# The gates' second half as seven products of quarters, and one product moved to its regular place

### What does this kernel compute?

```python
# h: residual stream, 256 tokens x 1024; all float32
k, v, f = split(rmsnorm(h, kv_norm) @ kv_w)        # K, v: 1024 columns each, f: 16
c = cumsum(log_sigmoid(f + kv_b_f))
q, og = split(rmsnorm(h, fox_norm) @ w_in, [1024]) # queries and gates, 1024 each
for each of 16 heads:                              # width 64, causal
    o = softmax(mask(q @ k.T / 8 + c_i - c_j)) @ v
h = h + (o * sigmoid(og)) @ w_out
h = h + hier_moe(rmsnorm(h, ffn_norm))             # 32 experts, top 2 of a group
```

### Which lines change?

`g1` joins the list of pieces that are done by seven products. Its last three products (C1, C2, C3) now stand among the first three heads, where g0's stood; g0's move into the regular alternation. The plain computation of g1 after head 2, and VectorE's `take_gate`, go away; ScalarE's four sigmoids stand one head later, each pair behind the scaling of its piece. ScalarE's `finish` of q1 moves from behind head 0's exponential into the loop of pieces. K1's A1 moves from before the forget gates to behind K0's B2. The ring place that holds the source sums (FOX_BASE + 8) is given free by g1's C3.

```diff
-SEVEN = ["K0", "K1", "v0", "v1", "q0", "q1", "g0"]
+FOX_ORDER = ["K0", "K1", "v0", "v1", "q0", "q1", "g0", "g1"]
...
-PIECE_JOB.update({FOX_BASE + 8: "g0C3", FOX_BASE + FOX_AT["g1"]: "f_g3", FOX_BASE + FOX_AT["y1"]: "f_y11"})
+PIECE_JOB.update({FOX_BASE + 8: "g1C3", FOX_BASE + FOX_AT["y1"]: "f_y11"})
...
             product("K0", "A1")
             pe.wait_ge(main[0].h_added, ROUNDS * QUARTERS + START)
-            product("K1", "A1")
...
             product("K0", "B2")
-            for j in range(1, len(SEVEN)):
+            for i, j in zip(FOX_ORDER, FOX_ORDER[1:]):
...
-                if j > 1:
-                    product(SEVEN[j], "A1")
-                product(SEVEN[j - 1], "C1")
-                product(SEVEN[j], "B1")
+                product(j, "A1")
+                product(i, "C1")
+                product(j, "B1")
...
             for i in range(FH + 4):
-                if i == EARLY:
-                    down_cols(["f_g2", "f_g3"], FOX_BASE + FOX_AT["g1"], foxT)
...
                 if i < EARLY:
-                    product(SEVEN[-1], f"C{i + 1}")
+                    product(FOX_ORDER[-1], f"C{i + 1}")
...
             def gate_f(i):
-                if i < 2:
-                    act.wait_ge(sem("scaled"), 5)
-                else:
-                    await_evacuated(act, f"f_g{i}")
+                act.wait_ge(sem("scaled"), 5 + i // 2)
                 gs = gT_f[:, 2 * i:2 * i + 2, :]
                 a.activation(gs, gs, ACT.Sigmoid).then_inc(sem("gate_done"), 1)
...
-                if i == 0:
-                    finish(SEVEN[-2])
-                if i == EARLY - 1:
-                    gate_f(0)
-                    gate_f(1)
-                    gate_f(2)
-                    gate_f(3)
+                if i == EARLY:
+                    for n in range(4):
+                        gate_f(n)
...
-                if i == EARLY:
-                    take_gate(2)
-                    take_gate(3)
```

More of the change, by code:

```diff
@@ L93, in sums_order @@
     order = ["T1K0", "S3k", "S1k", "S2k", "S4k", "T1K1"]
-    for j in range(1, len(SEVEN)):
-        i = SEVEN[j - 1]
+    for j in range(1, len(FOX_ORDER)):
+        i = FOX_ORDER[j - 1]
         order += ["T2" + i, "T3" + i, "T4" + i]
-        if j + 1 < len(SEVEN):
-            order.append("T1" + SEVEN[j + 1])
+        if j + 1 < len(FOX_ORDER):
+            order.append("T1" + FOX_ORDER[j + 1])
         order += {2: ["S1f", "S2f"], 3: ["S3f", "S4f"]}.get(j, [])
-    last = SEVEN[-1]
+    last = FOX_ORDER[-1]
     return order + ["T2" + last, "T3" + last, "T4" + last]
@@ L131, in bank_jobs, with product @@
     products = 0
-    def product(j, key):
+    def product(p, key, banks=(6, 1, 2, 3, 5, 7)):
         nonlocal products
-        add([SEVEN[j] + key], [(6, 1, 2, 3, 5, 7)[products % 6]])
+        add([p + key], [banks[products % len(banks)]])
         products += 1
-    for j, key in ((0, "A1"), (1, "A1"), (0, "B1"), (0, "A2"), (0, "B2")):
-        product(j, key)
+    for key in ("A1", "B1", "A2", "B2"):
+        product(FOX_ORDER[0], key)
     add(["f_f", "f_rb", "f_c"], [4, 0, 0])
-    for j in range(1, len(SEVEN)):
-        if j > 1:
-            product(j, "A1")
-        for n, key in ((j - 1, "C1"), (j, "B1"), (j - 1, "C2"), (j, "A2"), (j - 1, "C3"), (j, "B2")):
-            product(n, key)
+    for i, j in zip(FOX_ORDER, FOX_ORDER[1:]):
+        for p, key in ((j, "A1"), (i, "C1"), (j, "B1"), (i, "C2"), (j, "A2"), (i, "C3"), (j, "B2")):
+            product(p, key)
     for i in range(FH + 4):
@@ L148, in bank_jobs @@
             for n in range(3):
-                product(len(SEVEN) - 1, f"C{n + 1}")
-            add(["f_g2", "f_g3"], [5, 6])
+                product(FOX_ORDER[-1], f"C{n + 1}")
         if i < FH:
@@ L169 @@
 PIECE_JOB = {0: "g_q1", 1: "g_k1", 2: "g_v01", 3: "g_v11", 4: "g_r01", 5: "g_r11", 7: "g_y11"}
-PIECE_JOB.update({FOX_BASE + FOX_AT[n]: n + "C3" for n in SEVEN})
-PIECE_JOB.update({FOX_BASE + 8: "g0C3", FOX_BASE + FOX_AT["g1"]: "f_g3", FOX_BASE + FOX_AT["y1"]: "f_y11"})
+PIECE_JOB.update({FOX_BASE + FOX_AT[n]: n + "C3" for n in FOX_ORDER})
+PIECE_JOB.update({FOX_BASE + 8: "g1C3", FOX_BASE + FOX_AT["y1"]: "f_y11"})
 W_OUT_LEFT = {6: 1, FOX_BASE + FOX_AT["y0"]: 2}
@@ L1176, in _ @@
             product("K0", "B2")
-            for j in range(1, len(SEVEN)):
-                if j == 2:
+            for i, j in zip(FOX_ORDER, FOX_ORDER[1:]):
+                if j == "v0":
                     b = fill("f_c")
@@ L1182, in _ @@
                     full(pe.matmul(b[0:FH, P:T], lf_n[:, 1, :], upto[:, 0:P], start=False, stop=True), "f_c")
-                if j > 1:
-                    product(SEVEN[j], "A1")
-                product(SEVEN[j - 1], "C1")
-                product(SEVEN[j], "B1")
[L1187 to L1190, removed]
+                product(j, "A1")
+                product(i, "C1")
+                product(j, "B1")
+                product(i, "C2")
+                product(j, "A2")
+                product(i, "C3")
+                product(j, "B2")
             pe.wait_ge(sem("c_row"), 16 * FH)
@@ L1405, in _ @@
             spread_first("K0")
-            spread_first("K1")
             roots("f")
@@ L1414, in _ @@
                     await_evacuated(act, "f_c")
+                spread_first(FOX_ORDER[j])
                 if j > 1:
-                    spread_first(SEVEN[j])
-                    finish(SEVEN[j - 2])
+                    finish(FOX_ORDER[j - 2])
                 if j == 3:
@@ L1934, in scale_tokens @@
                 v.tensor_tensor(dst, dst, rstd_bc[:].unsqueeze(1).to_broadcast([P, 4, T]), ALU.mult).then_inc(sem("scaled"), 1)
[L1936 to L1939, removed]
             dve.wait_ge(sem("qk_halves"), 1)
@@ L1956, in _ @@
             add_A2("K0")
-            for j in range(1, len(SEVEN)):
-                p, new = SEVEN[j - 1], SEVEN[j]
+            for j in range(1, len(FOX_ORDER)):
+                p, new = FOX_ORDER[j - 1], FOX_ORDER[j]
                 for n in ("T2", "T3", "T4"):
@@ L1963, in _ @@
                 add_B1(new)
-                if j + 1 < len(SEVEN):
-                    summed.add("T1" + SEVEN[j + 1])
+                if j + 1 < len(FOX_ORDER):
+                    summed.add("T1" + FOX_ORDER[j + 1])
                 add_C2(p)
@@ L1971, in _ @@
                 add_C3(p)
-                if j < len(SEVEN) - 1:
+                if j < len(FOX_ORDER) - 1:
                     scale_tokens(p)
-            last = SEVEN[-1]
+            last = FOX_ORDER[-1]
             summed.add("T2" + last)
@@ L1980, in _ @@
                     add_B2(last)
-                    scale_tokens(SEVEN[-2])
+                    scale_tokens(FOX_ORDER[-2])
                     summed.add("T4" + last)
```

### What did one profiled run look like?

How to read it: one execution, slowest core, us unless ns; L and a number is a source line. 1 busy time by engine, 2 the same in 40 slices (tenths; PEclk the granted TensorE clock), 3 DMA queues, 4 the chain that set the end, 5 groups by cost and what they waited for, 6 DMA issues and landing times.

```text
span 1206.4 us, 13513 instructions
## 1 busy us (share of the span) xinstructions
PE 865.2 (72%) x5581; PEld 450.8 (37%) x5581; DVE 252.1 (21%) x604; ACT 157.1 (13%) x343; POOL 79.5 (7%) x143
## 2 busy tenths in 40 slices
PE   7999996646565656558899999984655556565656
PEld 6655552221212212125589974631212121212221
DVE  2052231011010101010477652420101010101012
ACT  1353110000000000000311361210000000000002
POOL 1000018300000000000000000082000000000000
PEclk9999999788787878879999999997969787878888
DMA  9862789999999999999985445799999999999996
GB/s 349 290 249 94 290 359 426 429 426 428 431 428 426 430 430 426 428 430 414 389 294 195 158 192 209 291 427 426 429 427 427 429 429 426 430 430 426 428 421 261
DMA packets 66674, 444.25 MB, mean 368 GB/s; under 512 B 11689, under 2 KB 11697, under 8 KB 46146
## 3 DMA queue, kind: packets, MB, share of 16 engines
q1 hardware_dynamic: 66114, 443.57, 89.5%
q10 hardware_dynamic: 512, 0.02, 0.0%
HBM read 442.51 MB, written 1.05 MB: 368 GB/s over the span
## 4 chain that ended last, share of the span: by engine, by line
DMA 46%; PE 46%; SPq 3%; DVE 2%; issue 2%; ACT 1%; DVEq 0%
DMA ring<-in_expert_w_down_dram 18%; DMA ring<-in_expert_w_gate_dram 14%; DMA ring<-in_expert_w_up_dram 13%; PE ps L1042 9%; PE ps L1069 6%; PE ps L861 5%; PE ps L873 5%; PE ps L831 5%; PE ps L819 3%; PE ps L1027 2%; PE ps L857 2%; SPq L555 2%; PE ps L1011 2%; PE ps L1087 1%; SPq L548 1%
## 5 line engine op out<-in xcount | busy, mean ns | idle before, releaser
L1042 PE MATMUL ps<-ring,xT 128*32 128x512 f32 x1792 | 228.0, 667 | 160.9 <-DMA ring<-in_expert_w_up_dram 146.2
L1069 PE MATMUL ps<-ring,xT 128*32 128x512 f32 x992 | 136.8, 707 | 116.9 <-DMA ring<-in_expert_w_down_dram 114.1
L1042 PEld LDWEIGHTS ps<-ring,xT 128*32 128x32 f32 x1792 | 62.8, 121 | 315.6 <-issue 273.8
L1069 PEld LDWEIGHTS ps<-ring,xT 128*32 128x32 f32 x992 | 34.8, 127 | 207.0 <-issue 135.3
L1790 DVE TENSOR_TENSOR h<-h,ps 128x512 f32<-128x512 f32 x64 | 43.8, 688 | 294.3 <-PE ps L1087 294.2
L1776 DVE TENSOR_TENSOR xT<-xT,ps 128x512 f32<-128x512 f32 x16 | 11.0, 688 | 413.0 <-PE ps L1042 392.3
L1011 PE MATMUL ps<-area,xn 128*128 128x128 f32 x512 | 65.3, 287 | 27.1 <-DVE area L1752 16.4
L1011 PEld LDWEIGHTS ps<-area,xn 128*128 128x128 f32 x512 | 61.9, 201 | 40.5 <-DVE h L1790 21.1
L1087 PE MATMUL ps<-xT,rstd_bc 128*128 128x512 f32 x128 | 59.4, 605 | 0.0
L831 PE MATMUL ps<-ring,xT 128*128 128x512 f32 x128 | 56.0, 594 | 0.0
L706 POOL TENSOR_TENSOR area<-counts,limits 128x224 f32<-128x224 f32 x2 | 1.1, 574 | 733.0 <-PE ps L1027 733.0
(11 more groups left out here) (261 smaller groups left out, 818.8 us busy)
## 6 DMA issues: line engine op xcount, KB each, us to landing
ring<-in_expert_w_gate_dram SPq DMA_DIRECT2D x62, 2048.0 KB, 19.6
ring<-in_expert_w_up_dram SPq DMA_DIRECT2D x62, 2048.0 KB, 21.4
ring<-in_expert_w_down_dram SPq DMA_DIRECT2D x60, 2048.0 KB, 21.7
ring<-in_gla_w_in_dram SPq DMA_DIRECT2D x6, 2048.0 KB, 19.2
ring<-in_kv_w_dram SPq DMA_DIRECT2D x4, 2048.0 KB, 20.0
ring<-in_fox_w_in_dram SPq DMA_DIRECT2D x4, 2048.0 KB, 19.5
ring<-in_gla_w_out_dram SPq DMA_DIRECT2D x2, 2048.0 KB, 11.0
area<-in_expert_w_gate_dram SPq DMA_DIRECT2D x2, 2048.0 KB, 10.1
```

Source lines behind the costliest of these rows:

```text
L1042: mm = pe.matmul(PS[quarter(j), a, :], xgT[:, c, quarter(j)], ws[j][:, c, :], start=(c == 0), stop=(c == DC - 1))
L1069: mm = pe.matmul(PS[quarter(j), 2 + half, :], hidT[:, f, quarter(j)], w, start=(f == 0), stop=(f == FC - 1))
```

### How fast was the old version?

| | us |
|---|---|
| median of three runs | 1208.02 |
| lowest, highest | 1207.79, 1211.36 |
| profiled execution | 1208.17 |
| its span | 1206.4 |

### What was expected?

The prediction took FoX as bound by TensorE's work in order, with DMA half idle. It summed 5.1 us lost less 2.6 gained to 2.5 us slower: 1210.4 us, range 1207.4 to 1212.6.

### What happened to the run time?

Change in run time: +0.18%.

Timed in turns on the same chips, 22 runs of each kernel: the changed kernel took 1212.43 us (median), the kernel before 1210.49 us. The ratio is 1.0018, with a 95% interval from 1.0011 to 1.0025: slower by about 2.2 us, a small difference but one clear of zero. The kernel before came out higher here than in its first three runs (1208.02 us), so the two kernels are compared by the ratio.

What follows compares the result with a forecast made beforehand.

Steps and rivals of the forecast that it cites:

- Seven products for the plain computation: g1 on TensorE: removing 13.98 us of plain work and adding seven products, 12.5 us, gives back about 1.4 us.
- The cover lost at the pipeline's start: Start of the heads' pipeline: without plain g1 above it, the first product with v comes late; 4 us lost.
- two sigmoids under the plain computation: ScalarE beside plain g1: two sigmoids, 1.15 us, ran under its cover, with a table load of 1.28 us.
- Table load back to the exponential: ScalarE behind the copy for the first product with v: this 1.28 us load delays the next heads' pair about 1.1 us.
- K1's first product (A1) moved into a wait of 1.48 us: TensorE ahead of K0's C1: A1 fills the wait for VectorE's T2; estimated 1.2 us gained.
- the softplus chain ahead of T2 stays where it is: VectorE ahead of K0's C1: this chain does not move, so filling the 1.48 us wait was estimated to gain 1.2 us.
- no change by the bound of 0.3%: Whole kernel: 2.5 us slower, 0.2%, counted as no change; chances 0.72 within 0.3%, 0.23 slower, 0.05 faster.
- The strongest way to a slower end: Heads' pipeline: ScalarE's lateness comes again, 1.1 us in each of two or three more pairs, giving about 1213 us.
- the assumption that every microsecond of FoX is one of the time: FoX to MoE: the MoE's start hangs on FoX's end, so each microsecond of FoX counts fully in the kernel's time.

### Why the prediction met the size and failed where it called it no change

**The main cause.** (K0 and K1 are the two pieces of keys; A1, A2, B1, B2, C1, C2 and C3 are the seven products of a piece; T2 is the sum of weights that C1 needs.) Computing the gates' second half plainly had cost TensorE 13.8 us behind head 2, and in that stretch ScalarE and VectorE got the heads' pipeline going unseen. Seven products of quarters at 1.79 us cost 12.5 us but stand ahead of that place, so that stretch no longer covers the start of the pipeline. TensorE then stood 3.90 us ahead of the first product with v (1.61 us before), waiting for ScalarE, which had head 3's exponential, a table load of 1.28 us, four sigmoids in 2.19 us and a copy to do in that order. With the four sigmoids and their table loads left out of both kernels, the loss from K0's product C1 to the block of output products behind the heads shrank from 4.0 to 0.45 us in the traces. The times agree (from 0.18% to 0.04%), but their intervals of about 0.1% decide less.

**The sum.** The prediction summed 5.1 us lost and 2.6 gained, 2.5 us slower, 0.2%. Measured: 0.18% (0.11 to 0.25%), about 2.2 us. Its parts against the traces:

- Seven products for the plain computation, 1.4 us gained: 1.3 us.
- The cover lost at the pipeline's start, 4 us: 3.3 us up to the first product with v, which came 8.1 us behind the last of the seven products where 8.6 had been forecast. Another 0.5 us went in a wait ahead of the last C3 that the prediction had not named: 1.10 us instead of 0.64. That product had moved on in the cycle of six banks to the one that head 1's scores still held, and the 1.10 us ended with VectorE's mask of that head. The prediction counted two sigmoids under the plain computation; three of the four ran there.
- Table load back to the exponential, 1.1 us: 1.6 us. With TensorE kept busy by dead products through its wait it was 1.0 us, so the term was right and 0.6 us came on top: behind an idle of 3.90 us the granted clock read 0.75 and then 0.50 (1.2 GHz) until about 714 us. The prediction had no such term.
- K1's first product (A1) moved into a wait of 1.48 us, 1.2 us gained: 0.1 us in the traces. The product left its old place (1.9 us gained), but TensorE's clock fell to half in the two products that follow the forget gates, and these took 1.6 us longer. With this move alone the kernel took 0.9990 of the time of the kernel before (0.9981 to 0.9999), which is 1.2 us; the traces do not account for that. The reason given, that the softplus chain ahead of T2 stays where it is, is not what the rows show: VectorE began T2 only when K0's product B2 was done (0.97 us of waiting for TensorE ahead of it in the kernel before).

Added up, the traces say 4.0 us lost from K0's product C1 to the block behind the heads and 0.1 gained ahead of it, 3.9 us and not 2.5. With the gain taken from the times with that move alone (1.2 us, by its interval 0.1 to 2.3) it is 2.8 us, inside the measured 1.3 to 3.0. So the size is in part luck: the gain of 1.2 us shows in the times and not where the prediction looked for it in the traces, and the 0.5 us too little behind the table load stood against 0.2 us too much in the cover.

**What was wrong.** The failed step is the last one, "no change by the bound of 0.3%". A sum of +2.5 us, made of terms read from rows, is a forecast of slower, and 22 runs of each kernel put the loss of 0.18% clear of zero. Inside the sum a term is missing, the fall of the clock behind a long wait, 0.6 us. And the gain of K1's first product had the wrong ground: in the traces the lower clock took 1.6 us back of what the empty place gave, and 0.1 us was left of the 1.2. The strongest way to a slower end (the delay coming again in two or three further pairs of heads) did not happen: from the second product with v on, the next ones came 2.96 us apart, as before.

**What stays open.** First, the clock around K0's product B1, the one behind the forget gates: it fell to half for some 3 to 7 us in the four traces that have K1's first product moved, and in one of the three that have it at its old place. That one needed 18.65 us from K0's A1 to K0's C1, the two others 15.40 and 15.43, and the four with the move between 15.29 and 15.30. So the fall does not need the move. With the product at its old place a fall comes on top of the wait of 1.48 us; with the product moved the wait is gone and the fall stands in for it. A gain of 1.2 us in the times would fit if the kernel before falls to half clock in a part of its executions. Two things speak for it, and no run counted it: the execution that was traced with the product at its old place and the fall took 1215.60 us, the highest of nine of its kernel, and the two without the fall took 1208.17 us, where 24 of 33 executions of the kernel before took over 1209.6, and 1206.70 us, the lowest of eleven.

Second, the changed kernel reached the MoE's first down product 3.67 us late in its trace (792.27 against 788.60 us) and ended 2.7 us late, so the assumption that every microsecond of FoX is one of the time did not hold between these two traces. But from the block behind the heads to the end the seven traces took between 463.2 and 465.4 us, and those with the gates' second half in seven products stand at both ends. The missing 1.0 us lies within that scatter, and a difference of two spans decides nothing about the last microsecond.

### What carries over to other kernels?

A plain block of work on the bound engine may be worth more than its own time: see what the other engines do under it before shortening or moving it. A Strassen-like scheme that saves 1.3 us of TensorE also adds sums and scalings on VectorE and takes the cover away from ScalarE's table loads. When the work is moved, look for another covered stretch for those loads (or the sigmoids); no run here tried one. And when the sum of a forecast is larger than the noise of many runs, call it by its sign.

### What did the runs show of the hardware that was not expected?

TensorE's granted clock fell at an idle of 3.90 us in the changed kernel and not at one of 1.61 us in the kernel before. Windows of the changed kernel (start and end, length, TensorE's busy time, clock, DMA share, GB/s):

```profile
708.00:710.00 2.00, 0.00 (x0) 1.00 1.02 418
710.00:712.00 2.00, 0.94 (x6) 0.75 1.02 418
712.00:714.00 2.00, 2.00 (x11) 0.50 1.03 412
714.00:716.00 2.00, 2.00 (x15) 0.90 0.43 172
```

It was back at 1.00 from 716 us. With the wait filled by dead products it never left 1.00. With K1's first product at its old place the same idle of 3.90 us brought 0.50 for longer (712 to 718 us), and the second product with v came 4.96 us behind the first instead of 4.55. The Trainium skill, page "TensorE: Matmul & The Clock Gate", section "What's actually happening", knows two levels, 1.2 and 2.4 GHz, with the lower one as the state of an idle engine; the rows above agree with that.

The clock also fell where TensorE was busy: behind K0's A1 and the 32 instructions of only 16 columns each that make the forget gates (3.72 us) the windows from 598 to 602 us read 0.59 and 0.56 in the changed kernel. From K0's A1 on the engine had no idle but 0.48 us. In the kernel before, K1's A1 stands between these two and the clock kept 1.00; but with the same order of products it fell to 0.50 in another trace, so the order alone does not decide it.
